# Rotary embedding in an attention input projection: partner rows by four small transfers inside SBUF instead of three products with a signed permutation

## The chip, the cores and the metric

The kernel runs on one core of a Trainium2 chip. The metric is the device time of one launch in microseconds; the time of a kernel is the median of several runs. A profile is one more execution, taken by the hardware profiler; times in it count from the start of its span.

## The reference: what is computed

One inference step of a small decoder trunk: a Conformer convolution layer and a differential attention layer, each with a norm, one input projection and one output projection, for 1024 new positions of one sequence and 4 new tokens for each of 8 others (1056 columns in all). The change lies in the attention layer's input projection, between the product with `w_in` and the storing of rotated queries and keys:

```
def rope(x, pos):
    half = ROT_DIM // 2
    inv_freq = ROPE_THETA ** (-jnp.arange(half, dtype=jnp.float32) / half)
    ang = pos.astype(jnp.float32)[:, None] * inv_freq[None, :]
    cos = jnp.cos(ang)[:, None, None, :]
    sin = jnp.sin(ang)[:, None, None, :]
    xr = x[..., :ROT_DIM].astype(jnp.float32)
    x1, x2 = xr[..., :half], xr[..., half:]
    rot = jnp.concatenate([x1 * cos - x2 * sin, x2 * cos + x1 * sin], axis=-1).astype(x.dtype)
    return jnp.concatenate([rot, x[..., ROT_DIM:]], axis=-1)
...
    z = jnp.einsum('ntd,de->nte', h, w_in)
    q, k, v, gate = jnp.split(z, [Q_W, Q_W + KV_W, Q_W + 2 * KV_W], axis=-1)
    q = rope(q.reshape(n, t, N_HEADS, 2, HEAD_DIM), pos).reshape(n, t, N_KV_HEADS, GROUP, 2, HEAD_DIM)
    k = rope(k.reshape(n, t, N_KV_HEADS, 2, HEAD_DIM), pos)
```

ROT_DIM is 16, so of each head half of 64 dimensions only the first 16 are rotated: dimension i pairs with i + 8, for i from 0 to 7.

## The kernel before, in words

The projection's 5120 output columns are cut into 40 units of 128: units 0 to 15 are queries, 16 to 19 keys, 20 to 23 values, 24 to 39 the gate. A unit holds its 128 columns on partitions and all 1056 tokens in the free dimension. Weights and activations are each split into a high and a low part, and a unit is 72 products (3 chunks of 352 tokens, 8 slices of the depth, 3 combinations of high and low) into one of two sets of three PSUM banks. The function `unit` (L243) issues them; unit 0 goes by the norm's tiles as they come (L381).

Each engine runs its own program in this part. They meet at a barrier when the part begins, and then by semaphores.

- SP issues all transfers, in the order in which its program stands. `load_unit` (L213) fetches the weights of the unit two ahead into `w_raw`; L1259 stores a rotated query unit, L1266 a rotated key unit, L1139 and L1140 the rows of keys and values in the reference's layout.
- TensorE runs the units. After unit u it multiplies the finished unit u - 1 with a signed permutation (`swap_mm`, L1147), so that each rotated row receives its partner with the sign, in banks 6, 7 and one bank more. From unit 18 on it also turns the rows of unit u - 2 (L1333 and L1339, transposes into banks 6 and 7 and one bank more).
- ScalarE, once unit u is done, makes the high part of the weights of unit u + 2 (`w_hi`, L219), copies unit u out of PSUM into `qs` (L1375, L1392), and from unit 18 on copies the turned rows out (L1169, L1174).
- GpSimd makes the low part `w_lo` (L223) and then `qc`, the unit times the cosine table (L1423).
- VectorE first runs its part of the norm (L357, L348). Then, for each query and key unit, it multiplies the swapped rows in PSUM with the sine table into `rsn` (L1445, three pieces) and adds `qc` and `rsn` into `qr` (L1452).

TensorE's waits at this place are for `w_lo` of the unit, for the earlier unit's copying out (`qs_ready`), for `rs_ready` before a unit's third chunk (the bank that the swap used), and for the copies of turned rows: before the swap, and after every block of transposes, by this line of TensorE's loop over units 16 to 25:

```
                        if u - 1 < NQK:
                            pe.wait_ge(rows_ready, 3 * (u - 2 - JT) + 2)
```

Of the kernel before, what the change touches and what calls it, by code (L numbers as in the profile page):

```python
# [22 lines left out]
F32 = mybir.dt.float32  # L23
# [3 lines left out]
ALU = mybir.AluOpType  # L27
# [60 lines left out]
def host_constants():  # L88

    pos = np.concatenate([np.arange(NP_TOK), np.tile(PAST + np.arange(NT), NB)]).astype(np.float32)  # L90
    half = ROT // 2
    inv = np.float32(THETA) ** (-np.arange(half, dtype=np.float32) / np.float32(half))
    ang = pos[None, :] * inv[:, None].astype(np.float32)
    cos, sin = np.ones((P, T), np.float32), np.zeros((P, T), np.float32)
    swap = np.zeros((P, P), np.float32)
    for c in range(2):
        for i in range(half):
            a, b = HD * c + i, HD * c + half + i
            cos[a] = cos[b] = np.cos(ang[i])
            sin[a] = sin[b] = np.sin(ang[i])  # L100
            swap[b, a], swap[a, b] = -1.0, 1.0
    t = np.arange(P)
    causal = np.where(t[None, :] <= t[:, None], 0.0, MASKED).astype(np.float32)

    g, c, h, s = np.meshgrid(np.arange(NG), np.arange(2), np.arange(GH), np.arange(NT), indexing="ij")
    g, c, h, s = (v.reshape(-1) for v in (g, c, h, s))
    newmask = np.where(np.arange(NT)[None, :] <= s[:, None], 0.0, MASKED).astype(np.float32)
    rows = np.zeros((P, NG * GH * NT), np.float32)
    rows[np.arange(P), (g * GH + h) * NT + s] = 1.0
    cc = np.stack([1.0 - c, c], 1).astype(np.float32)  # L110
    small = np.concatenate([np.eye(P, dtype=np.float32), swap, causal, rows, newmask, cc], 1)
    return {"c_small": small, "c_cos": cos, "c_sin": sin}


N_SMALL = 3 * P + NG * GH * NT + NT + 2


def build(nc, a, o):

    ctx = ExitStack()  # L120
    with ctx:
# [17 lines left out]
        ident = small[:, 0:P]  # L139
        swap = small[:, P:2 * P]  # L140
        causal = small[:, 2 * P:3 * P]
        rowsel = small[:, 3 * P:3 * P + 64]
        newmask = small[:, 3 * P + 64:3 * P + 68]
        cc = small[:, 3 * P + 68:3 * P + 70]
        ones = place("ones", [P, P])
# [811 lines left out]
        with nc.Block() as block:  # L957
# [157 lines left out]
        rsn = [place(f"rsn{s}", [P, T], F32, at) for s in range(2)]  # L1115
        qs_ready, qc_ready, swapped, rs_ready, qr_ready = (sem(x) for x in (
            "qs_ready", "qc_ready", "swapped", "rs_ready", "qr_ready"))
        qr_out = [sem("qr_out0"), sem("qr_out1")]
# [22 lines left out]

        def swap_mm(pe, u, s):

            pe.wait_ge(qs_ready, u + 1)
            pe.wait_ge(rs_ready, u)
            for c, b in enumerate((6, 7, 3 * s + 2)):
                mm = pe.matmul(ps[:, b, 0:CH], swap, qs[s][:, c * CH:(c + 1) * CH], start=True, stop=True)  # L1147
            mm.then_inc(swapped, 1)

# [98 lines left out]
        with nc.Block() as block:  # L1248
            @block.sync
            def _(sp):  # L1250
                sp.dma_start(cos[:, :], a["c_cos"]).then_inc(consts_in, 16)
                sp.dma_start(sin[:, :], a["c_sin"]).then_inc(consts_in, 16)

                with sp.Fori(0, JT // 2) as i:
                    for s in range(2):
                        load_unit(sp, U_ATT + 2 * i + s + 2, s, att_src(2 * i + s + 2))
                    for s in range(2):
                        sp.wait_ge(qr_ready, 2 * i + s + 1)
                        sp.dma_start(q_d[2 * i + s], qr[s][:, :]).then_inc(qr_out[s], 16)  # L1259

                for u in range(JT, NQK):
                    s = u % 2
                    load_unit(sp, U_ATT + u + 2, s, att_src(u + 2))
                    if JT <= u - 1 < NR:
                        sp.wait_ge(qr_ready, u)
                        sp.dma_start(k_d[u - 1 - JT], qr[1 - s][:, :]).then_inc(qr_out[1 - s], 16)  # L1266
                    v = u - 2
                    if v >= JT:
                        out_rows(sp, v)
# [30 lines left out]
            def _(pe):  # L1300
                def proj(u, s, first=False):

                    def before(c):
                        if c == 0 and not first:
                            pe.wait_ge(qs_ready, u - 1)
                        if c == 2 and not first:
                            pe.wait_ge(rs_ready, u - 1)
                    unit(pe, U_ATT + u, s, s, h_hi, h_lo, before_chunk=before)

                unit_by_tile(pe, U_ATT, 0, 0, norms[1])  # L1310
                pe.wait_ge(Norm.h_ready, norms[1].t + KD)
                proj(1, 1, True)
                swap_mm(pe, 0, 0)
                with pe.Fori(1, JT // 2) as i:
                    for s in range(2):
                        u = 2 * i + s
                        proj(u, s)
                        swap_mm(pe, u - 1, 1 - s)

                def turn_rows(v):  # L1320
# [4 lines left out]
                    if v < NR:  # L1325
                        pe.wait_ge(qr_ready, v + 1)
                        pe.wait_ge(rs_ready, v + 1)
                    else:
                        pe.wait_ge(qs_ready, v + 1)
                        pe.wait_ge(rs_ready, min(v, NR))  # L1330
                    pe.wait_ge(rows_ready, 3 * (v - JT))
# [9 lines left out]
                for u in range(JT, NQK + 2):  # L1341
                    s = u % 2

                    def before(c, u=u):
                        if c == 0:
                            pe.wait_ge(qs_ready, min(u - 1, NQK))
                        if c == 1 and u - 3 >= JT:
                            pe.wait_ge(rows_ready, 3 * (u - 3 - JT + 1))
                        if c == 2:
                            pe.wait_ge(rs_ready, min(u - 1, NR))  # L1350
                    unit(pe, U_ATT + u, s, s, h_hi, h_lo, before_chunk=before)
                    if u - 2 >= JT:
                        turn_rows(u - 2) if u - 1 < NQK else None
                        if u - 1 < NQK:
                            pe.wait_ge(rows_ready, 3 * (u - 2 - JT) + 2)
                    if u - 1 < NR:
                        swap_mm(pe, u - 1, 1 - s)
                    if u == NQK:
# [77 lines left out]
            @block.vector  # L1436
            def _(dve):
                norm_dve(dve, norms[1], C_NG2)
                dve.wait_ge(consts_in, 48)

                def rot(u, s, out_turn):

                    dve.wait_ge(swapped, u + 1)
                    for c, b in enumerate((6, 7, 3 * s + 2)):
                        ins = dve.tensor_tensor(rsn[s][:, c * CH:(c + 1) * CH], ps[:, b, 0:CH],  # L1445
                                                sin[:, c * CH:(c + 1) * CH], ALU.mult)
                        if c == 2:
                            ins.then_inc(rs_ready, 1)
                    dve.wait_ge(rs_ready, u + 1)
# [902 lines left out]
```

## Time and profile before

| | us |
|---|---|
| median of 3 runs | 2389.41 (2389.21 to 2389.46) |
| span of the profiled execution | 2381.3 |
| TensorE busy in the span | 2128.5 (89%) |
| GpSimd busy | 1346.5 (57%) |
| VectorE busy | 1181.2 (50%) |
| ScalarE busy | 1025.4 (43%) |
| mean granted TensorE clock | 0.928 of full speed |

The profiled execution has no time outside its span on record; the median of the runs lies 8.1 us above the span. The busy shares are means over stages with different limits. The part that the change touches lasts from about 910 us (the barrier) to about 1264 us (the end of the last value unit's successor), and is read by its own rows.

### The profile page before, as it was taken

To read this page: it belongs to the slowest core of one execution; us is meant where nothing else is said; L and a number is where in the kernel's file an instruction comes from. 1 tells how busy PE (TensorE), PEld (TensorE's weight loads), DVE (VectorE), ACT (ScalarE), POOL (GpSimd) and SP (SyncE) were. 2 spreads that over 40 slices of the span, in tenths; PEclk is the share of its full clock that TensorE was granted. 3 is DMA by queue.
4 is the path that set the end of the run, shared out by engine and by line. 5 is a ranking of instruction groups with operands and counts; after the bars stand their busy time and mean duration, and the time that the engine had idled before them with its cause. 6 is when DMAs were issued, how large, how long until landed. Compare 5 with 4: busy or idle time off the path is not lost. (4 is left out here: it accounts for less than half of the span.)

```text
span 2381.3 us, 38450 instructions
## 1 busy us (share of the span) xinstructions
PE 2128.5 (89%) x13067; PEld 1923.6 (81%) x13067; DVE 1181.2 (50%) x2199; ACT 1025.4 (43%) x1961; POOL 1346.5 (57%) x810
## 2 busy tenths in 40 slices
PE   5999999999539998999989997888888887998998
PEld 5999999999429998999889995656656665666998
DVE  4698898898876003222200004765757673346001
ACT  5555555555554112111112115776767773224111
POOL 3799999999954234334411226776777771225233
PEclk7999999999759998999999997898879898998999
DMA  7121211212124213232222322001000006872221
GB/s 251 45 62 61 66 53 54 62 53 62 43 91 146 69 55 118 72 98 72 81 91 90 107 95 93 19 19 38 19 29 19 10 15 190 259 256 63 64 80 73
DMA packets 182073, 192.98 MB, mean 81 GB/s; under 512 B 11434, under 2 KB 147059, under 8 KB 181331
## 3 DMA queue, kind: packets, MB, share of 16 engines
q1 hardware_dynamic: 181952, 191.48, 25.5%
q8 instruction: 63, 1.03, 0.2%
q14 instruction: 58, 0.48, 0.1%
HBM read 145.52 MB, written 47.63 MB: 81 GB/s over the span
## 5 line engine op out<-in xcount | busy, mean ns | idle before, releaser
L223 POOL TENSOR_TENSOR w_lo<-w_raw,w_hi 128x1024 fp32r<-128x1024 f32 x116 | 280.7, 2421 | 599.5 <-ACT w_hi L219 599.5
L243 PE MATMUL ps<-Hhi,w_hi 128*128 128x352 f32 x1704 | 559.8, 329 | 18.7 <-POOL w_lo L223 12.1
L243 PE MATMUL ps<-Hhi,w_lo 128*128 128x352 f32 x1704 | 548.5, 322 | 0.0
L243 PE MATMUL ps<-Hlo,w_hi 128*128 128x352 f32 x1704 | 548.3, 322 | 0.0
L219 ACT ACTIVATE w_hi<-w_raw 128x1024 fp32r<-128x1024 f32 x116 | 122.1, 1053 | 660.3 <-PE ps L243 243.5
L787 DVE SCALAR_TENSOR_TENSOR ps<-U,dww,ps 128x512 f32<-128x512 f32 x608 | 402.9, 742 | 0.0
L701 POOL TENSOR_TENSOR pool_acc<-pool_acc,prod 128x1024 f32<-128x1024 f32 x144 | 346.5, 2406 | 31.0 <-ACT prod L648 22.7
L243 PEld LDWEIGHTS ps<-Hhi,w_hi 128*128 128x128 f32 x1704 | 321.4, 189 | 28.4 <-POOL w_lo L223 18.8
L243 PEld LDWEIGHTS ps<-Hlo,w_hi 128*128 128x128 f32 x1704 | 321.9, 189 | 2.2
L243 PEld LDWEIGHTS ps<-Hhi,w_lo 128*128 128x128 f32 x1704 | 321.2, 188 | 0.0
L648 ACT ACTIVATE prod<-U,dww 128x1024 f32<-128x1024 f32 x176 | 197.0, 1147 | 250.0 <-POOL pool_acc L701 143.5
L1684 ACT ACTIVATE p<-ps,stats 128x512 f32<-128x512 f32 (+3 forms) x384 | 220.9, 586 | 112.6 <-DVE stats L1762 73.2
L1762 DVE TENSOR_REDUCE stats<-ps 128x1 f32<-128x512 f32 (+3 forms) x384 | 195.3, 549 | 116.2 <-PE ps L1591 81.2
L1842 POOL TENSOR_TENSOR p<-p,p 128x128 f32<-128x128 f32 (+7 forms) x128 | 182.2, 1423 | 10.7
L845 PE MATMUL ps<-Ghi,w_hi 128*128 128x352 f32 x672 | 147.4, 328 | 20.5 <-POOL Glo L954 11.1
L919 DVE TENSOR_TENSOR Y<-ps,xres 128x1056 f32 x16 | 20.1, 1258 | 290.9 <-PE ps L845 290.8
L1601 PE MATMUL ps<-small,p 128*128 128x128 f32 x576 | 114.0, 313 | 45.2 <-DVE aTlo L1795 39.5
L845 PE MATMUL ps<-Glo,w_hi 128*128 128x352 f32 x672 | 146.1, 326 | 0.0
L845 PE MATMUL ps<-Ghi,w_lo 128*128 128x352 f32 x672 | 145.7, 324 | 0.0
L1445 DVE TENSOR_TENSOR rsn<-ps,sin 128x352 f32<-128x352 f32 x60 | 27.7, 518 | 217.2 <-PE ps L1147 217.2
L845 PEld LDWEIGHTS ps<-Ghi,w_hi 128*128 128x128 f32 x672 | 115.8, 191 | 22.2 <-issue 22.2
L1601 PEld LDWEIGHTS ps<-small,p 128*128 128x128 f32 x576 | 76.7, 162 | 65.1 <-DVE aTlo L1795 44.6
(249 smaller groups left out, 3922.3 us busy)
## 6 DMA issues: line engine op xcount, KB each, us to landing
w_raw<-conv_w_in SPq DMA_DIRECT2D x48, 512.0 KB, 3.9
w_raw<-attn_w_in SPq DMA_DIRECT2D x40, 512.0 KB, 4.6
kpage<-cache_k SPq DMA_DIRECT2D x64, 256.0 KB, 3.0
vpage<-cache_v SPq DMA_DIRECT2D x64, 256.0 KB
res<-Y SPq DMA_DIRECT2D x2, 4224.0 KB, 16.7
gate<-sg SPq DMA_DIRECT2D x16, 528.0 KB, 4.0
sgl<-gate SPq DMA_DIRECT2D x16, 528.0 KB, 4.5
xres<-res SPq DMA_DIRECT2D x16, 528.0 KB, 3.9
```

The lines of the kernel that those rows point to most:

```text
L219: act.activation(whi[s][:, :, :], raw[s][:, :, :], ACT.Copy).then_inc(w_hi, 1)
L223: pool.tensor_tensor(wlo[s][:, :, :], raw[s][:, :, :], whi[s][:, :, :].bitcast(F32), ALU.subtract).then_inc(w_lo, 1)
L243: mm = pe.matmul(ps[:, 3 * dst + c, 0:CH], w[:, k, :], r(k)[:, c * CH:(c + 1) * CH], start=start and k == 0 and w is whi[s] and r is rhs_h ...
L648: act.activation(prod[r % 2][:, :], U[s][:, q:q + NP_TOK], ACT.Copy, scale=dww[:, bass.ds(2 * i + s, 1), q]).then_inc(prod_ready, 1)
L701: pool.tensor_tensor(pacc[:, :], pacc[:, :], prod[k % 2][:, :], ALU.add).then_inc(prod_free, 1)
L787: dve.scalar_tensor_tensor(out=halves[h], in0=uk, scalar=wk, in1=halves[h], op0=ALU.mult, op1=ALU.add).then_inc(dve_step.sem, dve_step.up())
L845: mm = pe.matmul(ps[:, 3 * d + c, 0:CH], w[:, kk % KD, :], r[:, kk, c * CH:(c + 1) * CH], start=(kk == 0 and w is wh and r is Ghi), stop=( ...
L1445: ins = dve.tensor_tensor(rsn[s][:, c * CH:(c + 1) * CH], ps[:, b, 0:CH], sin[:, c * CH:(c + 1) * CH], ALU.mult)
L1601: mm = pe.transpose(ps[:, 4 + tg % 2, (b - b0) * P:(b - b0 + 1) * P], p0[x % QT][:, b * P:(b + 1) * P], ident)
L1684: act.activation(dst[:, 512 * n:512 * n + width(x, n)], score_ap(x, n, c), ACT.Exp, bias=stat(x, peak), accum_out=stat(x, total)).then_inc ...
L1762: dve.tensor_reduce(stat(x, N_NM + 2 * c + n), score_ap(x, n, c), AX.X, ALU.max, negate=True).then_inc(mx_done, 1)
L1842: pool.tensor_tensor(a[:, 0:w], a[:, 0:w], b[:, 0:w], ALU.add).then_inc(comb_done, 1)
```

## The change

The three products with the permutation go, and with them TensorE's waits that guarded their banks. In their place SP issues four transfers of 8 rows each from `qs` to a new tile `qw` (two buffers), which bring every rotated row's partner to its place. The sign moves into the sine table. The tile's other rows are set to zero once, by two memsets on VectorE at the start of this part, and the sine table is zero there too. VectorE then makes `rsn` in one operation from `qw` and the sine table, both in SBUF. The constants lose the 128 columns of the permutation. SP's program for the query units is written anew: a load, a unit's four transfers and a store alternate by unit, where before two loads and two stores went by pairs.

```
-            sin[a] = sin[b] = np.sin(ang[i])
-            swap[b, a], swap[a, b] = -1.0, 1.0
+            sin[a], sin[b] = -np.sin(ang[i]), np.sin(ang[i])
...
-        def swap_mm(pe, u, s):
-
-            pe.wait_ge(qs_ready, u + 1)
-            pe.wait_ge(rs_ready, u)
-            for c, b in enumerate((6, 7, 3 * s + 2)):
-                mm = pe.matmul(ps[:, b, 0:CH], swap, qs[s][:, c * CH:(c + 1) * CH], start=True, stop=True)
-            mm.then_inc(swapped, 1)
+        def swap_rows(sp, u, s):
+
+            sp.wait_ge(qs_ready, u + 1)
+            for to, of in ((0, 8), (8, 0), (HD, HD + 8), (HD + 8, HD)):
+                sp.dma_start(qw[s][to:to + 8, :], qs[s][of:of + 8, :]).then_inc(swap_in[s], 16)
...
-                with sp.Fori(0, JT // 2) as i:
+                def store_q(j, s):
+                    sp.wait_ge(qr_ready, j + 1)
+                    sp.dma_start(q_d[j], qr[s][:, :]).then_inc(qr_out[s], 16)
+
+                def queries(i, first=False):
                     for s in range(2):
-                        load_unit(sp, U_ATT + 2 * i + s + 2, s, att_src(2 * i + s + 2))
-                    for s in range(2):
-                        sp.wait_ge(qr_ready, 2 * i + s + 1)
-                        sp.dma_start(q_d[2 * i + s], qr[s][:, :]).then_inc(qr_out[s], 16)
+                        u = 2 * i + s
+                        load_unit(sp, U_ATT + u + 2, s, att_src(u + 2))
+                        if first and s == 0:
+                            sp.wait_ge(qw_zero, 2)
+                        swap_rows(sp, u, s)
+                        if not (first and s == 0):
+                            store_q(u - 1, 1 - s)
+                queries(0, True)
+                with sp.Fori(1, JT // 2) as i:
+                    queries(i)
...
                     load_unit(sp, U_ATT + u + 2, s, att_src(u + 2))
+                    if u < NR:
+                        swap_rows(sp, u, s)
+                    if u == JT:
+                        store_q(JT - 1, 1 - s)
...
-                proj(1, 1, True)
-                swap_mm(pe, 0, 0)
+                unit(pe, U_ATT + 1, 1, 1, h_hi, h_lo)
                 with pe.Fori(1, JT // 2) as i:
                     for s in range(2):
                         u = 2 * i + s
-                        proj(u, s)
-                        swap_mm(pe, u - 1, 1 - s)
+                        pe.wait_ge(qs_ready, u - 1)
+                        unit(pe, U_ATT + u, s, s, h_hi, h_lo)
...
-                        if c == 2:
-                            pe.wait_ge(rs_ready, min(u - 1, NR))
                     unit(pe, U_ATT + u, s, s, h_hi, h_lo, before_chunk=before)
-                    if u - 2 >= JT:
-                        turn_rows(u - 2) if u - 1 < NQK else None
-                        if u - 1 < NQK:
-                            pe.wait_ge(rows_ready, 3 * (u - 2 - JT) + 2)
-                    if u - 1 < NR:
-                        swap_mm(pe, u - 1, 1 - s)
+                    if JT <= u - 2 and u - 1 < NQK:
+                        turn_rows(u - 2)
...
+                for s in range(2):
+                    dve.memset(qw[s][:, :], 0.0).then_inc(qw_zero, 1)
                 norm_dve(dve, norms[1], C_NG2)
...
-                    dve.wait_ge(swapped, u + 1)
-                    for c, b in enumerate((6, 7, 3 * s + 2)):
-                        ins = dve.tensor_tensor(rsn[s][:, c * CH:(c + 1) * CH], ps[:, b, 0:CH],
-                                                sin[:, c * CH:(c + 1) * CH], ALU.mult)
-                        if c == 2:
-                            ins.then_inc(rs_ready, 1)
+                    dve.wait_ge(swap_in[s], out_turn * 4 + 64)
+                    dve.tensor_tensor(rsn[s][:, :], qw[s][:, :], sin[:, :], ALU.mult).then_inc(rs_ready, 1)
```

On SP, the loop over pairs of query units stood as follows before (`w_raw_55` and `w_raw_56` are the two buffers of raw weights, `q_rot` the stored queries; the rows without an operand are waits and address arithmetic):

```order
L213 ISA
L213 DMA w_raw_55<-attn_w_in 128x8x128
L212 REGISTER_ALU
L213 ISA
L213 DMA w_raw_56<-attn_w_in 128x8x128
L1258 REGISTER_ALU
L1259 ISA
L1259 DMA q_rot<-qr_4532 128x1056
L1259 ISA
L1259 DMA q_rot<-qr_4533 128x1056
```

Now the same loop, for two units as well, reads:

```order
L210 ISA
L210 DMA w_raw_55<-attn_w_in 128x8x128
L1143 REGISTER_ALU
L1145 DMA qw_4540<-qs_4528 8x1056 x4
L1253 ISA
L1253 DMA q_rot<-qr_4533 128x1056
L209 REGISTER_ALU
L210 ISA
L210 DMA w_raw_56<-attn_w_in 128x8x128
L1145 DMA qw_4541<-qs_4529 8x1056 x4
L1253 ISA
L1253 DMA q_rot<-qr_4532 128x1056
```

The second load of a pair no longer follows the first directly: a unit's four transfers and the store of the unit before stand between them, and each store is now behind the following unit's transfers.

On TensorE, at the end of unit 18, the program before turns the rows of unit 16 and then swaps unit 17 (`small` holds the identity and the permutation), ahead of unit 19:

```order
L243 MATMUL ps<-Hhi,w_lo_59 128x352
L1333 MATMUL ps<-small,qr_4532 128x128 x8
L1339 MATMUL ps<-small,qr_4532 32x128
L1147 MATMUL ps<-qs_4529,small 128x352 x3
L243 MATMUL ps<-Hhi,w_hi_58 128x352
```

In the changed kernel the same place holds the transposes alone:

```order
L240 MATMUL ps<-Hhi,w_lo_59 128x352
L1332 MATMUL ps<-small,qr_4532 128x128 x8
L1338 MATMUL ps<-small,qr_4532 32x128
L240 MATMUL ps<-Hhi,w_hi_58 128x352
L240 MATMUL ps<-Hlo,w_hi_58 128x352
```

The three products, and the wait for the row copies ahead of them, are gone; unit 19 follows the transposes directly.

## Rows read from the trace of the kernel before

**Rows 1.** Busy time by stretch: us, busy by engine, PEclk, DMA share, GB/s.

```profile
1169.30:1173.00 3.70, 3.69 (x7) 2.29 (x8) 0.00 (x0) 0.09 (x1) 2.84 (x2) 0.54 0.02 4
...
1251.00:1255.00 4.00, 4.00 (x17) 4.00 (x16) 0.00 (x0) 0.00 (x0) 0.11 (x1) 0.57 0.84 242
...
1300.00:1440.00 140.00, 140.00 (x882) 140.00 (x881) 0.00 (x0) 24.00 (x24) 28.84 (x12) 1.00 0.33 106
```

**Rows 2.** Waits from 930 to 1210 us: us in total, times, longest.

```profile
DVE rsn L1445 <- PE ps L1147: 217.2, 20, 17.4
...
PE ps L1147 <- ACT rows L1169: 6.5, 3, 2.2
```

**Rows 3.** Waits from 1205 to 1445 us.

```profile
PE ps L243 <- ACT rows L1169: 6.5, 3, 2.2
```

**Rows 4.** Timeline of TensorE: start, duration, what, and in brackets the idle time before.

```profile
941.15 1.94 PE L1147 MATMUL ps<-qs,small 128*128 128x352 f32 x6
...
1152.78 1.94 PE L1147 MATMUL ps<-qs,small 128*128 128x352 f32 x6
...
1169.31 3.73 PE L1147 MATMUL ps<-qs,small 128*128 128x352 f32 x6 [2.16 <-ACT rows L1169]
...
1187.63 2.04 PE L1147 MATMUL ps<-qs,small 128*128 128x352 f32 x6 [2.16 <-ACT rows L1169]
...
1247.35 1.03 PE L1333 MATMUL ps<-small,qs 128*128 128x128 f32 x8
...
1250.67 0.43 PE L243 MATMUL ps<-Hhi,w_hi 128*128 128x352 f32 x1 [2.18 <-ACT rows L1169]
...
1263.79 1.03 PE L1333 MATMUL ps<-small,qs 128*128 128x128 f32 x8
```

**Rows 5.** Timeline of SP: transfers issued; a merged row's duration includes waits between.

```profile
1039.46 1.17 SPq L213 DMA_DIRECT2D w_raw<-attn_w_in  x2
...
1297.68 11.76 SPq L1134 DMA_DIRECT2D gate<-sga  x2
...
1412.14 11.76 SPq L1134 DMA_DIRECT2D gate<-sga  x2
```

**Rows 6.** Timeline of ScalarE around the ends of two query units.

```profile
1043.79 1.06 ACT L219 ACTIVATE w_hi<-w_raw 128x1024 fp32r<-128x1024 f32 x1 [21.00 <-DMA w_raw<-attn_w_in]
...
1047.24 1.06 ACT L219 ACTIVATE w_hi<-w_raw 128x1024 fp32r<-128x1024 f32 x1 [1.46 <-PE ps L243]
1048.21 1.03 ACT L1375 ACTIVATE qs<-ps 128x1056 f32<-128x1056 f32 x1
```

**Rows 7.** Timelines of GpSimd (POOL) and VectorE (DVE), in the same units.

```profile
1044.92 2.39 POOL L223 TENSOR_TENSOR w_lo<-w_raw,w_hi 128x1024 fp32r<-128x1024 f32 x1 [15.88 <-ACT w_hi L219]
...
1052.02 3.50 POOL L1423 TENSOR_TENSOR qc<-qs,cos 128x1056 f32<-128x1056 f32 x1
...
1050.45 2.74 DVE L1452 TENSOR_TENSOR qr<-qc,rsn 128x1056 f32<-128x1056 f32 x1
...
1063.58 1.26 DVE L1452 TENSOR_TENSOR qr<-qc,rsn 128x1056 f32<-128x1056 f32 x1
```

**Rows 8.** VectorE: the part's first row, and an earlier memset (min/median/max ns, starts).

```profile
910.04 2.54 DVE L357 SCALAR_TENSOR_TENSOR nh<-Y,cols,ps 128x1056 f32<-128x1056 f32 x2 [4.44 <-PEq L957]
...
L751 DVE MEMSET csum<- x1: 938/938/938, 62.7 to 62.7; 128x1056 f32 x1
```

**Rows 9.** Transfers: KB each, median us to landing; and an issue's ns on SP.

```profile
w_raw<-attn_w_in SPq DMA_DIRECT2D x40, 512.0 KB, 4.6
q_rot<-qr SPq DMA_DIRECT2D x16, 528.0 KB, 2.9
...
k_rows_sample<-rows SPq DMA_DIRECT2D x4, 16.0 KB, 4.0
...
L432 SPq DMA_DIRECT2D vecs<-final_norm_g x1: 356/356/356, 6.9 to 6.9; - x1
L1259 SPq DMA_DIRECT2D q_rot<-qr x16: 367/368/377, 946.2 to 1144.4; - x16
```

More of the change, by code:

```diff
@@ L94, in host_constants @@
     cos, sin = np.ones((P, T), np.float32), np.zeros((P, T), np.float32)
-    swap = np.zeros((P, P), np.float32)
     for c in range(2):
@@ L110, in host_constants @@
     cc = np.stack([1.0 - c, c], 1).astype(np.float32)
-    small = np.concatenate([np.eye(P, dtype=np.float32), swap, causal, rows, newmask, cc], 1)
+    small = np.concatenate([np.eye(P, dtype=np.float32), causal, rows, newmask, cc], 1)
     return {"c_small": small, "c_cos": cos, "c_sin": sin}
-N_SMALL = 3 * P + NG * GH * NT + NT + 2
+N_SMALL = 2 * P + NG * GH * NT + NT + 2
 def build(nc, a, o):
@@ L139, in build @@
         ident = small[:, 0:P]
[L140 to L144, printed above, removed]
+        causal = small[:, P:2 * P]
+        rowsel = small[:, 2 * P:2 * P + 64]
+        newmask = small[:, 2 * P + 64:2 * P + 68]
+        cc = small[:, 2 * P + 68:2 * P + 70]
         ones = place("ones", [P, P])
@@ L1115, in build @@
         rsn = [place(f"rsn{s}", [P, T], F32, at) for s in range(2)]
-        qs_ready, qc_ready, swapped, rs_ready, qr_ready = (sem(x) for x in (
-            "qs_ready", "qc_ready", "swapped", "rs_ready", "qr_ready"))
+        qw = [place(f"qw{s}", [P, T], F32, slot(44 + s)) for s in range(2)]
+        qs_ready, qc_ready, rs_ready, qr_ready, qw_zero = (sem(x) for x in (
+            "qs_ready", "qc_ready", "rs_ready", "qr_ready", "qw_zero"))
+        swap_in = [sem("swap_in0"), sem("swap_in1")]
         qr_out = [sem("qr_out0"), sem("qr_out1")]
@@ L1300, in _ @@
             def _(pe):
[L1301 to L1308, printed above, removed]
                 unit_by_tile(pe, U_ATT, 0, 0, norms[1])
                 pe.wait_ge(Norm.h_ready, norms[1].t + KD)
-                proj(1, 1, True)
-                swap_mm(pe, 0, 0)
+                unit(pe, U_ATT + 1, 1, 1, h_hi, h_lo)
                 with pe.Fori(1, JT // 2) as i:
@@ L1326, in turn_rows @@
                         pe.wait_ge(qr_ready, v + 1)
-                        pe.wait_ge(rs_ready, v + 1)
                     else:
                         pe.wait_ge(qs_ready, v + 1)
-                        pe.wait_ge(rs_ready, min(v, NR))
                     pe.wait_ge(rows_ready, 3 * (v - JT))
```

## Prediction

> **What bounds the kernel now.** I began with the page, which gives a busy share for the whole kernel only, and then read the stretch that the change touches. In the waits of the query and first key units, VectorE waits 217.2 us for the products with the permutation, which costs nothing by itself, while the only work for which TensorE waits is ScalarE's copying out of turned rows: 6.5 us in three waits before the products [rows 2], and 6.5 us more in three waits before later units [rows 3]. In the gate units, which have no swap, the stretch 1300 to 1440 us has TensorE busy for 140.00 of 140 us at clock 1.00 [rows 1]. So this stage is TensorE's: whatever it issues between units is paid in full, unless a wait takes its place.
>
> The period of a query unit is seen in the timeline of TensorE: the block of three products after unit 1 begins at 941.15, the one after unit 17 at 1152.78, so 16 units took 211.63, 13.227 each [rows 4]. What a unit alone takes is seen in the gate stage, where the stores of a pair are issued at 1297.68 and, five pairs later, at 1412.14: 114.46 / 10 = 11.446 [rows 5]. A swap thus costs TensorE 13.227 - 11.446 = 1.78 us.
>
> After unit 18 eight transposes follow, and then a wait of 2.16 for the row copies before the products, which then take 3.73 instead of 1.94 [rows 4]. In the stretch 1169.30 to 1173.00 the granted clock was 0.54, nearly the lower level of 1.2 GHz, and again 0.57 in 1251 to 1255, after the wait of 2.18 that ended at 1250.67 [rows 1, 4].
>
> **TensorE's part of the sum.** I count from the products at 941.15 (unit 1 has just ended) to the transposes at 1263.79 (unit 24 has just ended): 322.64 us [rows 4]. In the changed kernel 23 units and six blocks of transposes remain there. A block takes 1.14: it begins at 1247.35, and the next unit begins at 1250.67 after 2.18 of waiting [rows 4]. That makes 23 x 11.446 + 6 x 1.14 = 263.26 + 6.84 = 270.10. TensorE therefore gives back 52.54 us. The same by parts: 20 swaps x 1.78 = 35.6; six waits of 2.17 = 13.0; and the two stretches at lower clock, 3.7 x 0.46 + 4 x 0.43 = 3.4; together 52.0.
>
> Why the six waits go: three of them guard the banks into which the swap writes, and the other three are the same line of code after units 21 to 23, where no swap follows. What remains in their place is the wait before a unit's second third for the copies of the rows turned before it. Those come on ScalarE after w_hi and qs. In the kernel before the two large copies are done 1.14 + 2.17 = 3.3 after the unit's end, when TensorE goes on, and one small copy follows; a unit's second third begins 1.14 + 11.446 / 3 = 4.95 after the end of the unit before. I cost this wait at nothing: its cover is the first third of the next unit, and some 1.6 us are left of it.
>
> Whether the lower clock goes too is the one place where a row leaves room. The rows show the fall after waits of TensorE, yet not after each: the products at 1187.63, after a like wait, took 2.04 [rows 4]. I let both low stretches go with the waits; if they stayed, the sum would be 3.4 us worse, and the range carries both ends. [...]
>
> **Added at the start.** Two memsets of 128x1056 now stand ahead of the norm on VectorE, behind the barrier that opens this part: VectorE's first row there is at 910.04, after 4.44 us of waiting, and everything in the stage descends from it. A memset of the same shape took 938 ns [rows 8]. Nothing hides them, because the norm's tiles feed ScalarE, GpSimd and then unit 0 in turn: 2 x 0.94 = 1.88 less a small overlap; I take 1.85, with 0 as the other end if the barrier's last arrival covers them. The constants' load at the kernel's start, smaller by the permutation, I cost at nothing: the loads of x stand behind it on the same queue.
>
> **Added per unit, and its cover.** T is the end of unit u. ScalarE begins w_hi when the unit ends (1047.24) and has qs ready at 1048.21 + 1.03, that is T + 2.0 [rows 6]. Then SP issues four transfers of 8 rows (8 x 4224 B). A transfer of 8 partitions at the kernel's start held SP 0.36 us, so four hold it about 1.5 [rows 9]. Behind them on SP stand the store of the unit before (0.37 or so) and the next load of weights, which thus goes out at about T + 4.1, and lands 4.6 later [rows 9], at T + 8.7. ScalarE wants it at T + 11.4. Before, loads went out in pairs behind two stores: the pair of 1039.46 lets w_hi start at 1043.79 after a wait of 21.00 [rows 5, 6] and w_lo end at 1044.92 + 2.39 = 1047.31 [rows 7], while the swap block before the unit that needs it stood at 941.15 + 8 x 13.227 = 1046.97 and that unit began 1.8 later. It was 1.4 us from being late; one load per unit has more room.
>
> No row has a transfer SBUF to SBUF, so its landing L is bounded from the nearest: 528 KB from SBUF took 2.9, 16 KB of row stores 4.0 [rows 9]. I take 3, near the store from SBUF. By the Trainium skill (DMA: Bandwidth & Descriptors, section Anatomy of one DMA: a fixed part of some 2.0 us and a part by bytes), an estimate would be 2.0 + 0.03 MB / 436 GB/s = 2.1 us, and the sum would not move. With L = 3, the pair of VectorE operations (rsn, now one operation, and qr) runs from about T + 6.5 for twice 1.26 to twice 2.74 us [rows 7], so qr is ready by T + 9 to T + 12, and its store is not reached by SP before T + 14.9 (next unit's qs and four issues).
>
> How much cover there is: the closed loop is qs, four issues 1.5, L, two VectorE operations 2.5 to 5.5, store issue 0.4, load 4.6, w_hi and qs 2.0, which is 11.0 to 14.0 + L for two units. Two units last 22.9. So L is hidden up to 8.9 to 11.9 us. In the key units SP also issues two row stores in that chain (about 2 us more); I allow up to 3 us in all for a weight that comes late there.
>
> **Sum.** 52.54 - 1.85 = 50.7 us off the profiled span of 2381.3, so 2330.6. The median of 2389.41 lies 8.1 above that span, and I let that stay: 2338.7.
>
> **Rivals.**
>
> *The waits move.* The loads or the row copies become what TensorE waits for: either the six waits and low stretches come back at the next unit's second third (+16.4, the 13.0 and 3.4 above), or the loads keep their old pace and the margin of 1.4 is eaten by the 3.56 that a pair of units gets shorter, 2.2 x 8 pairs = +17. Either gives about 2355. For it: the margin was thin. Against it: the new order issues a load per unit, and the copies have 4.95 us.
>
> *The change does not give back TensorE's time*, as VectorE's or SP's chain sets 13.2 per unit anyway: only the waits and low stretches go, 2389.4 - 16.4 + 1.9 = 2375. Against it: TensorE has no wait in the query units.
>
> *The shared port.* qr took 2.74 beside GpSimd's qc, which took 3.50 itself, and a qr alone took 1.26 [rows 7]; rsn read PSUM before and reads two SBUF tiles now, so it can collide in the same way and make w_lo late by 1.3. If each of 23 units waited that long: +30, 2369. But w_lo begins 1.1 after w_hi and takes 2.4 [rows 6, 7], so it ends at T + 3.5, ahead of rsn, and has until T + 11.4. The Trainium skill (SBUF — State Buffer, section Who interferes with whom) says that VectorE with two SBUF inputs and a reading GpSimd exclude each other for a whole instruction; the 2.74 agrees.
>
> *Slower: the transfers are the bound.* If a transfer from qs to qw takes so long that the loop exceeds two units, all swapping units wait. Ten loops must lose 50.7 for a tie, so the loop must reach 28.0 and L 14.0 to 17.0; at L = 20 the loss is 10 x (8.1 to 11.1), about 96, less 50.7: 2435. Against it: no transfer of like size among the rows [rows 9] takes more than 4.0 us.
>
> **How the numbers follow.** Forecast 0.83; waits that move 0.08; TensorE's time not given back 0.03; port 0.02; transfers as the bound 0.04. The forecast's own range: up by 3.4 (low clock stays), 3 (late weights) and 3.4 (two low stretches more in the attention part, whose instructions now stand elsewhere in time) to 2348.5; down by 1.85 (memsets covered) and 3.4 (two low stretches fewer there) to 2333.5. With 0.83 in it, it serves as the range, rounded to 2333 to 2349. A change within 0.2% (4.8 us) is about what could not be told from none; faster 0.95, same 0.01, slower 0.04.
>
> **What would show it.** Right: units 2 to 17 at 11.45 apart on TensorE, no wait for row copies in it up to unit 24, granted clock 1.00 from unit 1 to there, weights landing before the unit ends, landing of qw near 3 us, and the first norm row of VectorE 1.9 later. Wrong: a wait of TensorE for w_lo or qs in the query units, ScalarE's qs waiting for qr, or SP held by the store of q.

## The result and the profile after

The changed kernel takes 2320.74 us (median of 4 runs, 2315.48 to 2323.60), the kernel before 2389.31 (4 runs beside it): ratio 0.9718, 95% interval 0.9701 to 0.9735, so 68.6 us less. Forecast were 2338.7 and a range of 2333 to 2349. The sign came as forecast, and in the stage that was changed the mechanism too; the time lies below the range.

SyncE's timeline divides the kernel. "Stage" below is from its load of cos, behind the barrier, to its first load of kraw; "attention stretch" is from its second load of kraw to q_samples, the loop over key groups that the change doesn't touch. In the kernel before:

```profile
909.98 0.35 SPq L1251 DMA_DIRECT2D cos<-c_cos  x1
...
1424.25 0.35 SPq L1221 DMA_DIRECT2D kraw<-k_rot  x1
1452.11 0.35 SPq L1221 DMA_DIRECT2D kraw<-k_rot  x1
...
1980.69 0.39 SPq L1923 DMA_DIRECT2D q_samples<-q_rot  x1
```

And after:

```profile
911.08 0.35 SPq L1248 DMA_DIRECT2D cos<-c_cos  x1
...
1373.38 0.35 SPq L1218 DMA_DIRECT2D kraw<-k_rot  x1
1401.24 0.34 SPq L1218 DMA_DIRECT2D kraw<-k_rot  x1
...
1916.40 0.39 SPq L1914 DMA_DIRECT2D q_samples<-q_rot  x1
```

The stage went from 514.27 to 462.30, 51.97 less, where the sum said 50.7. But the attention stretch went too, from 528.58 to 515.16, though not one of its instructions was changed. That is the part that the forecast lacked.

Two smaller pieces go the other way: the stage begins 1.1 later, and from q_samples to the end of the span the changed kernel takes 404.7 where the kernel before takes 400.6. So the two profiled executions lie only 60.2 apart (52.0 + 13.4 - 1.1 - 4.1). The medians lie 68.6 apart because the profiled execution of before was some 6 us quicker than its median and that of after 2.2 slower.

First the stage. The busy time by stretch (us, PE, PEld, DVE, ACT, POOL, PEclk, DMA share, GB/s), against [rows 1]:

```profile
930.00:1230.00 300.00, 296.17 (x1871) 295.18 (x1870) 50.33 (x40) 60.24 (x75) 109.71 (x46) 0.99 0.38 105
```

The waits of the same 300 us, against [rows 2, 3]:

```profile
ACT w_hi L216 <- PE ps L240: 216.9, 23, 9.6
DVE rsn L1439 <- DMA qw<-qs: 181.0, 20, 10.8
...
PE ps L1157 <- ACT rows L1166: 2.6, 1, 2.6
...
PE ps L1153 <- ACT rows L1171: 0.9, 1, 0.9
```

TensorE is busy for 296.17 of 300 us at clock 0.99. The six waits of 13.0 us are gone; the 3.5 that are left stand at the very end, at the transposes of the last value unit, and the kernel before has the same 2.6 and 0.9 there. ScalarE now waits for TensorE 23 times: TensorE paces, as the sum assumed. One unit on the other engines, from the timelines of SyncE, ScalarE and VectorE, against [rows 5 to 7]:

```profile
1049.87 2.70 SPq L1145 DMA_DIRECT2D qw<-qs  x4
1052.78 0.37 SPq L1253 DMA_DIRECT2D q_rot<-qr  x1
1053.41 0.39 SPq L210 DMA_DIRECT2D w_raw<-attn_w_in  x1
```

```profile
1047.84 1.06 ACT L216 ACTIVATE w_hi<-w_raw 128x1024 fp32r<-128x1024 f32 x1 [9.50 <-PE ps L240]
1048.81 1.03 ACT L1368 ACTIVATE qs<-ps 128x1056 f32<-128x1056 f32 x1
1059.23 1.06 ACT L216 ACTIVATE w_hi<-w_raw 128x1024 fp32r<-128x1024 f32 x1 [9.39 <-PE ps L240]
```

```profile
911.38 0.94 DVE L1432 MEMSET qw<- 128x1056 f32 x1 [4.36 <-PEq L954]
912.49 0.94 DVE L1432 MEMSET qw<- 128x1056 f32 x1 [0.17 <-issue]
913.34 2.41 DVE L354 SCALAR_TENSOR_TENSOR nh<-Y,cols,ps 128x1056 f32<-128x1056 f32 x2
...
1054.38 1.26 DVE L1439 TENSOR_TENSOR rsn<-qw,sin 128x1056 f32<-128x1056 f32 x1 [9.01 <-DMA qw<-qs]
1055.67 1.26 DVE L1443 TENSOR_TENSOR qr<-qc,rsn 128x1056 f32<-128x1056 f32 x1
```

The reader is to see three things. Two units end 1059.23 - 1047.84 = 11.39 apart (11.446 forecast). The first row of the norm comes 913.34 - 911.38 = 1.96 after VectorE's first row (1.85 forecast). And the four issues take 2.70, not 1.5: one of these transfers holds SyncE 0.625 us, where a store of 128 partitions holds it 0.367 and the load of 8 partitions by which the forecast went 0.356 [rows 9]. No run shows which difference between the two transfers of 8 partitions makes the 0.27. VectorE can begin 1.8 after the last issue (1052.57 to 1054.38), so they land within that. qr takes 1.26 each time and meets GpSimd no more.

Now the stretch that was not touched. TensorE's instructions come by transfers of their own, 16 KB each, on queue q8; in the runs below its count alone follows TensorE's program, while the other instruction queue, q14, stays at 58 or 59 packets. The DMA queues (packets, MB, share) of the kernel before:

```profile
q8 instruction: 63, 1.03, 0.2%
```

And of the changed one:

```profile
q8 instruction: 44, 0.72, 0.1%
```

In the kernel before they come all through the attention loop; after, none comes between 1545 and 1824 us, in the second and third trip. TensorE's waits for nothing that the profile shows ("issue") agree. Before there are two, up to 2.7 us, at the loop's first products, behind the branch back:

```profile
PE ps L1601 <- issue: 5.3, 2, 2.7
```

The changed kernel has none in the attention. So theory F was formed: whether the loop's instructions are still at hand when it branches back depends on the place of the loop in TensorE's instruction stream, counted modulo 16 KB, and the change, which takes some 106 instructions out ahead of it (counted in the built program), moved it from a bad place to a good one. Its rivals were the granted clock following from the lighter work before it (H), other addresses (C), and a share of time outside the span (B).

### The profile page after: what moved, and what is told of

It reads as the page before. It is cut to its first block and busy times, and to the rows that moved or that the text cites. A ratio compares the mean times of both kernels' runs of the same rounds, so it can differ in the third digit from the quotient of the medians.

```text
span 2321.1 us, 38206 instructions
## 1 busy us (share of the span) xinstructions
PE 2083.6 (90%) x12947; PEld 1897.4 (82%) x12947; DVE 1168.8 (50%) x2161; ACT 1024.3 (44%) x1961; POOL 1337.1 (58%) x810
## 5 line engine op out<-in xcount | busy, mean ns | idle before, releaser
L240 PE MATMUL ps<-Hhi,w_hi 128*128 128x352 f32 x1704 | 553.3, 325 | 12.2 <-POOL w_lo L220 12.2
L1833 POOL TENSOR_TENSOR p<-p,p 128x128 f32<-128x128 f32 (+7 forms) x128 | 182.0, 1422 | 10.7
L916 DVE TENSOR_TENSOR Y<-ps,xres 128x1056 f32 x16 | 20.1, 1258 | 290.9 <-PE ps L842 290.8
L1237 DVE TENSOR_TENSOR klo<-kraw,khi 128x512 fp32r<-128x512 f32 x8 | 6.2, 790 | 244.9 <-ACT khi L1232 235.0
```

The costliest lines, as they stand in the source:

```text
L240: mm = pe.matmul(ps[:, 3 * dst + c, 0:CH], w[:, k, :], r(k)[:, c * CH:(c + 1) * CH], start=start and k == 0 and w is whi[s] and r is rhs_h ...
L916: dve.tensor_tensor(y, pset(d), chunks(xres[d][:, :]), ALU.add).then_inc(op.y[d], 1)
L1833: pool.tensor_tensor(a[:, 0:w], a[:, 0:w], b[:, 0:w], ALU.add).then_inc(comb_done, 1)
```

## Experiments

All runs, medians in us. Ratio is against the kernel before on the same chip. Packets are those of 16 KB; stage and stretch are read from SyncE's timeline of one profiled execution per run, as above. The runs were made in groups on different chips, so across groups the ratios compare better than the medians.

| run | median | ratio, 95% interval | packets | stage | stretch |
|---|---|---|---|---|---|
| b_again | 2389.21 | 0.9998 (0.9987 to 1.0010) | 63 | 515.3 | 528.9 |
| b_nowait | 2378.11 | 0.9958 (0.9944 to 0.9973) | 63 | 506.1 | 531.2 |
| b_fill150 | 2380.36 | 0.9973 (0.9956 to 0.9990) | 45 | 521.9 | 513.6 |
| b_unroll | 2379.56 | 0.9956 (0.9942 to 0.9970) | 56 | 517.6 | 522.1 |
| after | 2320.74 | 0.9718 (0.9701 to 0.9735) | 44 | 462.3 | 515.2 |
| a_pad | 2319.53 | 0.9712 (0.9696 to 0.9728) | 44 | 462.2 | 515.0 |
| a_poolset | 2319.19 | 0.9701 (0.9684 to 0.9718) | 44 | 461.5 | 518.0 |
| a_shift48 | 2332.13 | 0.9765 (0.9749 to 0.9781) | 63 | 469.9 | 514.1 |
| a_fill50 | 2320.88 | 0.9725 (0.9705 to 0.9745) | 45 | 462.2 | 517.1 |
| a_fill97 | 2337.50 | 0.9801 (0.9781 to 0.9821) | 63 | 466.0 | 525.2 |
| a_fill106 | 2339.43 | 0.9801 (0.9778 to 0.9823) | 63 | 465.8 | 532.4 |
| a_fill180 | 2332.52 | 0.9775 (0.9756 to 0.9795) | 45 | 473.3 | 517.8 |
| a_again | 2363.22 | 0.9901 (0.9878 to 0.9923) | 45 | 505.1 | 513.6 |
| a_twice | 2363.38 | 0.9904 (0.9886 to 0.9923) | 44 | 507.2 | 515.3 |
| a_unroll | 2323.15 | 0.9721 (0.9709 to 0.9734) | 56 | 460.6 | 517.1 |

**The first four** asked where 18 us more could come from. b_again is the kernel before, unchanged.

> The kernel before, unchanged, profiled once more. Theory A (the excess gain over the forecast is no work of the changed stage: the profiled execution of before was a lucky one, and the clock grants in the attention part after it vary with where its instructions fall): the time of this execution lies about 2 us above its span, not 8, and spans of its runs near 2387; from the last key load to the start of the sample part the time is over the 405.6 us of the earlier profile. Rival B (8 us lie outside the span for this kernel whatever it does): spans near 2381 beside times near 2389.

Its profiled run took 2385.54 with a span of 2383.7: 1.8 us lie outside, not 8. B falls. The profiled run of before was simply one of the quicker ones (12 runs here reach from 2379.63 to 2392.65).

a_pad keeps the table of constants at its old width, so that what lies behind it has its old address:

```
-    small = np.concatenate([np.eye(P, dtype=np.float32), causal, rows, newmask, cc], 1)
+    small = np.concatenate([np.eye(P, dtype=np.float32), causal, rows, newmask, cc, np.zeros((P, P), np.float32)], 1)
-N_SMALL = 2 * P + NG * GH * NT + NT + 2
+N_SMALL = 3 * P + NG * GH * NT + NT + 2
```

> The changed kernel with the table of small constants padded to its old width, so that every later tile keeps its old address. Theory A: no change beyond the spread of the changed kernel, 2315 to 2324. Rival C (the attention part is faster because all tiles moved by 512 B): the attention part goes back to some 529 us between its marks and the time rises by 10 to 13 us, to about 2332.

Nothing moves; C falls. a_shift48 adds 48 products whose result is not read, ahead of unit 1:

```
+                pe.wait_ge(w_lo, U_ATT + 2)
+                for _ in range(48):
+                    pe.matmul(ps[:, 6, 0:CH], whi[1][:, 0, :], h_hi(0)[:, 0:CH], start=True, stop=True)
```

> The changed kernel with 48 products more ahead of unit 1, whose result nothing reads: everything behind starts 48 x 0.159 = 7.6 us later. Theory A: the stage up to the gate grows by 7.6, but the attention part changes by several us of its own, up or down, so the time differs from +7.6 by more than 3 us. Rivals B and C: the time rises by 7.6 plus or minus 1, to about 2328.

The stage is 7.6 longer, as long as the products last; the median is 11.4 above the changed kernel's, and the packets are 63 again. That differs from 7.6 by 3.8, as theory A (the clock depends on where in time the instructions fall) had said, and not by less than 1, as B and C had. So these runs don't settle A. They show that the stretches are not chance from one execution to the next: b_again and a_pad repeat those of their kernels within 0.4 us (528.9 for 528.6, 515.0 for 515.2). What speaks against A as the source of the 13 us is that the stretch goes with the packets and not with the time at which it begins: against the changed kernel, a_fill180 below begins the attention 8.6 later and its stretch is 2.7 longer, a_fill106 3.9 later and its stretch is 17.2 longer. a_poolset moves the two memsets to GpSimd:

```
             def _(pool):
+                for s in range(2):
+                    pool.memset(qw[s][:, :], 0.0).then_inc(qw_zero, 1)
                 norm_pool(pool, norms[1])
```

> The changed kernel with the two memsets on GpSimd, which waits there for the norm's first tile, instead of on VectorE. If the memsets cost what the sum says, VectorE's first norm row and all behind it come 1.9 us earlier, up to the gate units; if the barrier's last arrival covered them, nothing moves. By theory A the attention part then starts 1.9 earlier and may move by several us either way, so the total is 2319 less or plus 6.

The norm, and every unit up to the first key unit, comes 2.1 us earlier behind the barrier, so the 1.85 was right. The stage gains 0.8 only. From 1120 to 1180 us its waits show weights that land late there, which the changed kernel doesn't have:

```profile
ACT w_hi L216 <- DMA w_raw<-attn_w_in: 30.7, 3, 10.7
...
PE ps L240 <- ACT rows L1171: 1.0, 1, 1.0
```

**The place alone.** To move the loop without work, TensorE gets instructions that wait for something long since there, ahead of the first unit, where it sits idle. Two waits make one instruction. Before, moved by 150 (256 in all with the 106, counted as one whole packet, so the loop stands as in the changed kernel); after, moved by 106 (the place of before):

```
+                for _ in range(300):     # 212 in the changed kernel
+                    pe.wait_ge(consts_in, 16)
                 unit_by_tile(pe, U_ATT, 0, 0, norms[1])
```

> The kernel before with 150 extra instructions on TensorE that only wait for something long since there, ahead of the first attention product, where TensorE sits idle anyway; no work is added or taken away. They move the attention loop over key groups to the place, counted modulo 16 KB of instructions, that it has in the changed kernel. Theory F (the loop's place decides whether its instructions are fetched anew on each trip): 44 instruction packets and not 63, no wait 'issue' at the loop's ends, the stretch from the second load of kraw to q_samples 515 us and not 528, median 2376 to 2384. Theory H (the granted clock there follows from what TensorE did before, so from the removed products): attention stretch 528, median 2389 within 2.

> The changed kernel with 106 such instructions at the same place: no work added, the attention loop stands, modulo 16 KB, where it stands in the kernel before. Theory F: 63 instruction packets, waits 'issue' of 2 to 3 us at the ends of two trips, median 2325 to 2334 (after 2320.7). Theory H: median that of the changed kernel within 2, attention stretch 515.

The place carries the loss over and back. With the place of after, the kernel before has 45 packets (44 expected), no wait "issue" in the attention, and a stretch of 513.6. With the place of before, the changed kernel has 63, a stretch of 532.4, a median above the 2325 to 2334 that F had given, and this:

```profile
PE ps L378 <- issue: 12.0, 1, 12.0
PE ps L1594 <- issue: 5.1, 2, 2.7
```

The first line is the idle instructions themselves (0.113 us each); 8.5 of the 12.0 were idle time anyway, since the stage grew by 3.5. They cost b_fill150 7.6 in the stage. Net of that the place is worth 2388.43 - 2380.36 + 7.6 = 15.7 us there, and 2339.43 - 2320.74 - 3.5 = 15.2 us here. By the ratios the two are 14.0 and 16.3, and the intervals leave some 4 and 7 us either way: about 15, and no finer. H expected no change and falls.

How do two waits of 5.1 us in all become 17 in the stretch? The busy time by stretch of the changed kernel, for its first trips (to the third load of kraw, the fourth, and q_samples):

```profile
1401.00:1524.00 123.00, 105.48 (x646) 73.70 (x647) 84.48 (x268) 93.42 (x294) 94.49 (x97) 0.83 0.10 31
1524.00:1650.00 126.00, 109.47 (x704) 79.62 (x704) 87.21 (x279) 95.57 (x303) 99.12 (x101) 0.89 0.08 26
1650.00:1916.00 266.00, 231.21 (x1469) 171.30 (x1467) 177.22 (x565) 194.97 (x616) 200.08 (x205) 0.89 0.07 23
```

And of a_fill106:

```profile
1405.00:1528.00 123.00, 105.50 (x646) 73.75 (x647) 84.53 (x269) 93.38 (x294) 94.52 (x97) 0.83 0.10 31
1528.00:1661.00 133.00, 113.90 (x702) 82.87 (x701) 87.08 (x278) 95.81 (x303) 99.07 (x101) 0.86 0.08 26
1661.00:1937.00 276.00, 239.30 (x1471) 177.15 (x1469) 177.72 (x565) 195.59 (x615) 200.09 (x205) 0.86 0.07 22
```

Up to the first branch back they are equal. After it the same products keep TensorE busy for 4.4 and 8.1 us longer, at a lower mean clock (0.86 for 0.89), and it is idle for 2.6 and 1.9 us more. So most of the 17 is time at a lower clock. Behind q_samples some of it comes back: from there to the end a_fill106 takes 400.0 us and the changed kernel 404.7. The clock parts at the branch: the stretches right after it and some 25 us later, in the changed kernel,

```profile
1567.20:1573.20 6.00, 5.22 (x35) 3.35 (x34) 4.77 (x15) 6.00 (x20) 4.70 (x5) 1.00 0.27 91
...
1591.20:1601.20 10.00, 9.21 (x65) 6.36 (x65) 7.45 (x22) 9.33 (x29) 9.66 (x10) 1.00 0.11 33
```

and at the same distance in a_fill106, where the timeline of TensorE has a product at 1572.08 after 2.40 us of "issue":

```profile
1571.10:1577.10 6.00, 5.02 (x26) 3.24 (x25) 2.28 (x6) 2.43 (x6) 2.68 (x3) 0.72 0.26 91
...
1595.10:1605.10 10.00, 9.11 (x48) 7.41 (x48) 4.84 (x20) 7.44 (x24) 8.59 (x10) 0.66 0.00 1
```

That the stall brings the low clock is not shown by this, though. In a_poolset, which fetches nothing in this trip and has no such stall, the same trip is also slow, at a clock of 0.87:

```profile
1520.20:1649.40 129.20, 112.73 (x706) 82.48 (x705) 87.45 (x279) 96.28 (x304) 99.42 (x101) 0.87 0.08 25
```

Between the third and the fourth load of kraw, the runs without a fetch took 126.3 to 130.3 us, and those with one 132.4 to 134.0, but a_shift48 125.9 (the loops written out below are left aside). The place decides the fetching and, by the medians, the time; through which steps the stall becomes 15 us stays open.

**Other places.** The same edit with 97, 50 and 180 instructions:

> The changed kernel with 97 idle instructions on TensorE ahead of its first attention product: the attention loop stands where it stood with the 48 extra products, 9 instructions earlier than with 106. Theory F (place decides, and how long the wait at a trip's end is): 63 instruction packets, waits 'issue' of about 1.4 us at two trip ends as with the 48 products; since the clock came back right after those, the attention stretch from the second load of kraw to q_samples 514 to 519 and the median 2323 to 2328. Rival (each refetch costs the same 14 to 17 us, and the one profile of the 48 products was a lucky one): stretch 530, median 2336 to 2340.

> The changed kernel with 50 idle instructions at the same place. Theory F: 44 or 45 packets, no wait at trip ends, the instructions hidden in the idle time ahead of the first product, median 2319 to 2323. Rival (any idle instructions ahead disturb the clock later): 2325 or more.

> The changed kernel with 180 idle instructions at the same place, past the place of the kernel before. Theory F: 44 or 45 packets, attention stretch 513 to 516; the idle instructions cost about 180 x 0.113 less the 8.5 us of idle time that hides them, so 12 in the stage, median 2330 to 2335. Rival (the more idle instructions, the longer the attention part): stretch over 525, median over 2340.

50 and 180 behave as F says in packets and medians: no refetch, no loss beyond the idle instructions' own; only the stretch of 180 is longer, 517.8 for 513 to 516. 97 refetches, with waits of up to 1.9 us (3.2 in two), and its stretch of 525.2 lies between; its median of 2337.5 is far above the 2323 to 2328 expected, so the thought that a short wait does no harm falls. What stays open is a_shift48: same place within an instruction or two and the same 63 packets, yet a stretch of 514.1, and net of its stage a loss of 3.8 only. The profiled executions of these two were the quickest of their five, 6.5 and 5.3 us under the medians, so their stretches flatter them; that makes the difference of a_shift48 smaller and does not remove it. No run says why it lost less.

**The loop written out.** Does the fetching cost, or the miss at the branch back?

```
-                with pe.Fori(0, NG - 1) as g:
+                for g in range(NG - 1):
```

> The kernel before with TensorE's loop over key groups in the attention written out (three trips one behind the other, no branch back; same products in the same order). Theory F2 (what costs is the miss at the branch back, not the fetching itself): more instruction packets than 63, no wait 'issue' at the trips' ends, attention stretch 513 to 518 and not 528, stage 514 to 515, median 2370 to 2376. Rival F3 (fetching itself slows the loop): more packets, stretch 528 or more, median 2386 or more.

> The changed kernel with the same loop written out. Theory F2: attention stretch 513 to 518 as in the changed kernel, wherever its instructions lie, median 2317 to 2324. Rival F3: the changed kernel loses its gain, stretch 525 to 535, median 2333 to 2340.

No wait "issue" is left in the attention of either, and both have 56 packets. The changed kernel does as F2 said: 517.1, and 2.4 us more, within the spread. The kernel before meets neither: it gains 9.7 us, about two thirds of the place's worth, but its packets are fewer than 63, not more, its stretch is 522.1 and its median above 2376. This points to the miss at the branch as the larger part; whether streaming the loop costs a little of its own, one profiled execution each can't tell.

**The stage's terms.** b_nowait takes from the kernel before the wait for turned rows in units that no swap follows, and a_again adds three fp32 products per unit to the changed kernel after units 1 to 15 (results unread), with 219 idle instructions that keep the loop's place:

```
-                        if u - 1 < NQK:
+                        if u - 1 < NR:
                             pe.wait_ge(rows_ready, 3 * (u - 2 - JT) + 2)
```

```
+                def again(u, s):
+                    pe.wait_ge(qs_ready, u + 1)
+                    for c, b in enumerate((6, 7, 6)):
+                        pe.matmul(ps[:, b, 0:CH], ident, qs[s][:, c * CH:(c + 1) * CH], start=True, stop=True)
...
                         unit(pe, U_ATT + u, s, s, h_hi, h_lo)
+                        again(u - 1, 1 - s)
```

> The kernel before without the wait of TensorE for the turned rows in those units that no swap product follows (same number of instructions ahead of the attention loop). The working of the prediction: TensorE's three waits of 6.5 us at the next unit's first product vanish, stage 514.3 to 515.3 becomes 507 to 509, median 2381 to 2383. Rival: the wait only moves to the transposes or the next chunk, no change, 2389.

> The changed kernel with three fp32 products of the identity with qs added after units 1 to 15 (results unread), the swap transfers kept, and idle instructions so that the attention loop keeps its place modulo 16 KB. The working of the prediction (1.78 us of TensorE per triple, TensorE paces): stage 462.3 plus 26.7 = 489, median 2346 to 2349, attention stretch 515 under theory F, between 515 and 528 under theory H. Rival (TensorE's time is not what paces): stage under 475.

Without the wait the stage is 8.1 us shorter, its three waits of 6.5 [rows 3] and some low clock, and nothing takes their place. That is a little more than expected, and so is the median's gain (2378.11 for 2381 to 2383). With the products it is 42.8 longer. The expected 489 and 2346 to 2349 had left out the idle instructions: these last 24.3, 15.8 beyond the cover of 8.5, so 27.0 are left for 15 triples: 1.80 each, where the prediction had 1.78.

**The cover of the transfers.** a_twice issues each transfer twice, the second time into rows of qw that the sine table multiplies by zero:

```
                 sp.dma_start(qw[s][to:to + 8, :], qs[s][of:of + 8, :]).then_inc(swap_in[s], 16)
+                sp.dma_start(qw[s][to + 16:to + 24, :], qs[s][of:of + 8, :]).then_inc(swap_in[s], 16)
```

> The changed kernel with every swap transfer issued twice, the second time into rows of qw that the sine table multiplies by zero: 2.7 us more of SyncE per swapping unit. The working of the prediction (a closed loop of two units, 22.9 us, with 9 to 12 us of cover): stage 462 to 463, median 2319 to 2323. Rival read from the trace after (SyncE's own order closes a loop of one unit: w_hi and qs 2.0, four issues 2.7, store and load 1.0, landing 5.1, some 10.8 of 11.45 us): the loop becomes 13.4, each unit some 2 us longer once the lead in weights is used up, stage 485 to 500, median 2345 to 2360.

ScalarE's timeline shows the first and last of 17 units, where w_hi now waits for the load:

```profile
943.42 1.06 ACT L216 ACTIVATE w_hi<-w_raw 128x1024 fp32r<-128x1024 f32 x1 [9.47 <-PE ps L240]
...
1176.13 1.06 ACT L216 ACTIVATE w_hi<-w_raw 128x1024 fp32r<-128x1024 f32 x1 [11.51 <-DMA w_raw<-attn_w_in]
```

A unit takes (1176.13 - 943.42) / 17 = 13.69, 2.24 more than 11.45, for 2.7 us more of issuing. No lead in weights was there to use up, so the stage of 507.2 and the median of 2363.4 lie even above the rival's 485 to 500 and 2345 to 2360. The cover is 2.7 - 2.24, some 0.5 us. (The 9 to 12 in the expectation are how long the landing could have been; with a landing of 3 the prediction's loop left 5.9 to 8.9.)

## Why the prediction was wrong in size

- *Swaps leave TensorE (20 x 1.78).* Right: period 11.39 to 11.45, and 1.80 a triple when put back.
- *Six waits and two low stretches go.* Right, and b_nowait shows half of it alone; the 3.5 us of other waits at the tail are in both kernels.
- *Memsets 1.85.* Right: 1.96 in the trace, 2.1 when moved away.
- *Stage in all, 50.7.* Measured 52.0.
- *Four issues 1.5, load out at T + 4.1, landing T + 8.7.* Wrong: 2.7, and the load goes out 5.6 after w_hi begins (1053.41 - 1047.84). With the 5.1 of its landing that is 10.7 of 11.4.
- *Landing of qw, 3.* Within 1.8 of the last issue, so shorter than taken.
- *qr took 2.74 beside qc.* Misread in part: qr began at 1050.45, inside GpSimd's w_lo (from 1049.67 for 2.41 us), and ended 1.1 after it; qc began only at 1052.02. The sum does not use it.
- *A closed loop of two units, which hides a landing of up to 8.9 to 11.9 us.* Wrong, and only luck kept it from costing: SyncE's order closes a loop within one unit (w_hi and qs, four issues, store, load, landing), and a_twice puts its cover at 0.5 us. The rival of slow transfers was nearer than its 0.04 said.
- *8.1 us between span and median.* Misread: 1.8 lie outside the span, and the rest is that the profiled execution was a quick one (1.8 is b_again's figure). The sum went by the median all the same, so this moved nothing.
- *The attention part keeps its time within 3.4 us.* This is the step that failed. It was allowed a shift in time, two low stretches more or fewer; what moved was its place in TensorE's instruction stream. With 106 instructions fewer ahead of it the loop's second and third trip need no fetch, which is worth about 15 us. 52.0 of the stage and these make some 67 of the 68.6, as near as the intervals allow. a_fill106, which undoes this alone, gives 2339.4, and less the 3.5 of its idle instructions 2335.9, inside the range of 2333 to 2349.

The Trainium skill (Runtime: NRT & Kernel Launch, section Instruction fetch mechanics) bears on the step: TensorE's instruction memory holds 128 KiB, refilled in blocks of 16 KiB or 256 instructions, and a taken branch whose target is not in the current window of two blocks must fetch it before going on. The trace agrees with the blocks (0.72 MB in 44 packets, and 150 + 106 instructions bring the loop back to a good place) and with the stall (up to 2.7 us). It does not agree with a window of two blocks: a trip of some 1560 instructions, six blocks, was repeated with no packet at all between 1545 and 1824 us. The section also calls the crossing of a block mostly hidden; the bad place of this loop cost about 15 us of 2389.

## What to carry to other kernels

When a change adds or removes instructions on an engine, look at every later loop of that engine whose body is long: compare the instruction packets of the two traces and the waits "issue" at the branches back, and try the loop at another place with some idle instructions (here 50 to 180 told good places from bad) before believing a gain or loss that the change does not explain. A closed loop is to be followed through each queue's program order, not only through the data; here the queue that issues small transfers sat inside the loop that brings the weights. And the profiled execution's place among the runs is to be known before its span is set against their median.

## What the hardware showed beyond that

A transfer of 8 rows from SBUF to SBUF held SyncE 0.625 us (80 of them), a store of 128 partitions 0.367 and a load of 8 partitions 0.356. An instruction of TensorE that only waits, for something already there, took 0.11 us (12.0 us for 106, 20.1 for 180, 24.3 for 219). A loop whose trip has 704 products and as many weight loads (x704 and x704 between two loads of kraw above), some 1560 instructions with its waits and address arithmetic in the built program, ran its second and third trip without any fetch at three of the places tried (that of the changed kernel, and 50 and 180 instructions on) and fetched them anew at two (97 and 106 on); how the places are bounded was not mapped further.
